# The last layer norm of a two-block transformer kernel: four out tiles, another order on POOL, and a last tile finished in two halves

### What is the reference?

```python
def layer_norm_2(x, g, b):
    # mean and variance over the 1024 features, then y = (x - mean) * rsqrt(var + 1e-5) * g + b
...
    for i in range(DEPTH_2):
...
        h = layer_norm_2(DEEPNORM_ALPHA * h + gate[:, None, :] * y, ln_g[i], ln_b[i])
...
    return h
```

### Which lines change?

There are four out tiles in place of two, at another place in SBUF, each with a semaphore of its own, so a tile's buffer is needed again only four tiles later. On POOL, the addition for tile t comes right after the power for tile t + 1, from tile 0 on; before, the additions for tiles 0 and 1 came behind the powers of tiles 2 and 3, and the addition for tile 2 ahead of the power for tile 4. The first addition now stands between the power for tile 1 and the last split of a weight unit. For the last tile POOL has no addition: VectorE multiplies and adds one half of the features, then the other, and SyncE stores each half when it is done.

```diff
--- before.py
+++ after.py
@@ -65,6 +65,7 @@
 MODS = tuple([(ch, k) for ch in order for k in range(KT)] for order in MOD_ORDER)
 MOD_SLOTS = 4
 ROW_SLOTS = 2
+OUT_SLOTS = 4
 LN_TILES = (list(range(8)), [0, 1, 2, 3, 8, 9, 4, 5, 6, 7], list(range(8)))
 LN0 = (0, 8, 18)
 GRID = 64
@@ -331,7 +332,7 @@
     u_tmp = sb("u_tmp", [P, MOD_SLOTS, HALF], offset=after_u)
     x_hat = sb("x_hat", [P, 2, D], offset=after_u + 8192)
     res = sb("res", [P, 2, TC], offset=after_u + 16384)
-    out_tile = sb("out_tile", [P, 2, D], offset=after_u + 32768)
+    out_tile = sb("out_tile", [P, OUT_SLOTS, D], offset=after_u + 49152)
     g_row = sb("g_row", [P, D], offset=after_u + 40960)
     b_row = sb("b_row", [P, D], offset=after_u + 45056)
 
@@ -428,8 +429,8 @@
     pv_done, gate_ready, gated = sem("pv_done"), sem("gate_ready"), sem("gated")
     y_stored, y_loaded = sem("y_stored"), [sem(f"y_loaded{k}") for k in range(STAGED)]
     y_hi_done, y_split = sem("y_hi_done"), sem("y_split")
-    out_scaled, out_ready = sem("out_scaled"), sem("out_ready")
-    out_stored = [sem("out_stored0"), sem("out_stored1")]
+    out_scaled, out_ready, last_ready = sem("out_scaled"), sem("out_ready"), sem("last_ready")
+    out_stored = [sem(f"out_stored{s}") for s in range(OUT_SLOTS)]
     dve_step, pool_step = sem("dve_step"), sem("pool_step")
 
     block = ctx.enter_context(nc.Block())
@@ -580,7 +581,15 @@
         def store_out(i):
 
             sp.wait_ge(out_ready, i + 1)
-            sp.dma_start(a["out"][i], out_tile[:, i % 2, :]).then_inc(out_stored[i % 2], 16)
+            sp.dma_start(a["out"][i], out_tile[:, i % OUT_SLOTS, :]).then_inc(out_stored[i % OUT_SLOTS], 16)
+
+        def store_last():
+
+            i = S // P - 1
+            for h in range(2):
+                half = slice(h * HALF, (h + 1) * HALF)
+                sp.wait_ge(last_ready, h + 1)
+                sp.dma_start(a["out"][i, :, half], out_tile[:, i % OUT_SLOTS, half]).then_inc(out_stored[i % OUT_SLOTS], 16)
 
         def load_out(layer):
 
@@ -638,10 +647,11 @@
             sp.dma_start(dst[:, :], bass.AP(tensor=a[src].tensor, offset=0, ap=[[0, P], [1, D]])).then_inc(rows_loaded, 16)
         load_out(1)
 
-        for i in range(3, S // P):
+        for i in range(3, S // P - 1):
             store_out(i)
-        for s in range(2):
-            sp.wait_ge(out_stored[s], 16 * (S // P // 2))
+        store_last()
+        for s in range(OUT_SLOTS):
+            sp.wait_ge(out_stored[s], 16 * (S // P // OUT_SLOTS + (s == OUT_SLOTS - 1)))
         sp.wait_ge(res_stored, 16 * 5)
         sp.wait_ge(y_stored, 16 * 2 * STAGED)
     @block.gpsimd
@@ -791,24 +801,19 @@
         def add_row(t):
 
             pool.wait_ge(out_scaled, t + 1)
-            out = out_tile[:, t % 2, :]
+            out = out_tile[:, t % OUT_SLOTS, :]
             pool.tensor_tensor(out, out, b_row[:, :], ALU.add).then_inc(out_ready, 1)
 
         for n in range(BO_UNIT + W_SLOTS, BO_UNIT + KT + W_SLOTS):
             split(n)
         pool.wait_ge(rows_loaded, 16 * 2)
-        for i in range(4):
-            root(2, i)
-            if i < 2:
-                split(BO_UNIT + KT + W_SLOTS + i)
-            else:
-                add_row(i - 2)
-        add_row(2)
-        root(2, 4)
-        add_row(3)
-        for t in range(4, S // P):
-            if t + 1 < S // P:
-                root(2, t + 1)
+        root(2, 0)
+        split(BO_UNIT + KT + W_SLOTS)
+        root(2, 1)
+        add_row(0)
+        split(BO_UNIT + KT + W_SLOTS + 1)
+        for t in range(1, S // P - 1):
+            root(2, t + 1)
             add_row(t)
     @block.tensor
     def _(pe):
@@ -1444,13 +1449,19 @@
         def normalise_last(i):
 
             n, place = LN0[2] + i, i % 2
-            s = n % ROW_SLOTS
             if i == 0:
                 dve.wait_ge(rows_loaded, 16 * 2)
             dve.wait_ge(ln_norm, n + 1)
-            if i >= 2:
-                dve.wait_ge(out_stored[place], 16 * (i // 2))
-            dve.tensor_tensor(out_tile[:, place, :], x_hat[:, place, :], g_row[:, :], ALU.mult).then_inc(out_scaled, 1)
+            if i >= OUT_SLOTS:
+                dve.wait_ge(out_stored[i % OUT_SLOTS], 16)
+            out = out_tile[:, i % OUT_SLOTS, :]
+            if i < S // P - 1:
+                dve.tensor_tensor(out, x_hat[:, place, :], g_row[:, :], ALU.mult).then_inc(out_scaled, 1)
+                return
+            for h in range(2):
+                half = slice(h * HALF, (h + 1) * HALF)
+                step(dve.tensor_tensor(out[:, half], x_hat[:, place, half], g_row[:, half], ALU.mult))
+                dve.tensor_tensor(out[:, half], out[:, half], b_row[:, half], ALU.add).then_inc(last_ready, 1)
         swap = [(n + 16) % 32 for n in range(32)]
 
         def turn_rope(kind, pair):
```

### What does the profiler show before the change?

One profiled execution on the slowest core, in us unless ns is written; L12 is line 12 of the kernel. 1 busy time (PEld: TensorE's weight loads), 2 busy tenths in 40 slices (PEclk: granted clock), 3 DMA queues, 4 the chain that ended last, 5 costly groups with the idle time before them and its releaser, 6 DMA issues.

```text
span 2140.3 us, 36611 instructions
## 1 busy us (share of the span) xinstructions
PE 2016.5 (94%) x14756; PEld 1669.2 (78%) x14756; DVE 1078.3 (50%) x2172; ACT 872.7 (41%) x1632; POOL 813.8 (38%) x586
## 2 busy tenths in 40 slices
PE   7999999999989899999999899899999999999895
PEld 6878878877867778877777678778888888888774
DVE  5466457658555555445555623623433443334525
ACT  4100101100125465667666610645555555555501
POOL 3433333323346423211211225545434444444446
PEclk9999999999999999999999899999999999999997
DMA  4322332322223100000000323221121111112142
GB/s 164 136 83 87 107 98 70 128 89 74 75 89 133 57 34 21 33 33 33 33 21 24 128 88 111 74 80 49 41 60 40 43 58 50 44 47 70 60 143 113
DMA packets 48326, 156.00 MB, mean 73 GB/s; under 512 B 5280, under 2 KB 8224, under 8 KB 48032
## 3 DMA queue, kind: packets, MB, share of 16 engines
q1 hardware_dynamic: 47152, 152.40, 21.4%
q10 hardware_dynamic: 1008, 1.27, 0.2%
HBM read 132.94 MB, written 20.71 MB: 72 GB/s over the span
## 4 chain that ended last, share of the span: by engine, by line
PE 80%; DVE 8%; issue 4%; ACT 4%; POOL 2%; DMA 0%; POOLq 0%; DVEq 0%; SPq 0%; ACTq 0%
PE psum L818 22%; PE psum L819 20%; PE psum L820 20%; PE psum L993 6%; PE psum L954 6%; PE psum L970 4%; ACT logits L1193 1%; DVE logits L1525 1%; PE psum L827 1%; DVE win L1318 1%; POOL out_tile L795 1%; PE psum L920 1%; DVE prob_t L1542 1%; DVE a_raw_q L1467 1%; ACT logits L1202 0%
## 5 line engine op out<-in xcount | busy, mean ns | idle before, releaser
L818 PE MATMUL psum<-u_hi,w_hi 128*128 128x512 f32 (+1 forms) x1440 | 549.3, 381 | 12.3 <-DVE u_lo L1441 7.5
L655 POOL CAST w_hi<-w_raw 128x1024 fp32r<-128x1024 f32 x140 | 153.7, 1098 | 1023.2 <-DMA w_raw<-weights_in 1023.2
L819 PE MATMUL psum<-u_lo,w_hi 128*128 128x512 f32 (+1 forms) x1440 | 530.3, 368 | 0.0
L820 PE MATMUL psum<-u_hi,w_lo 128*128 128x512 f32 (+1 forms) x1440 | 530.3, 368 | 0.0
L657 POOL TENSOR_TENSOR w_lo<-w_raw,w_hi 128x1024 fp32r<-128x1024 f32 x140 | 351.7, 2512 | 11.2
L818 PEld LDWEIGHTS psum<-u_hi,w_hi 128*128 128x128 f32 x1440 | 276.4, 192 | 65.5 <-DVE u_lo L1441 8.1
L820 PEld LDWEIGHTS psum<-u_hi,w_lo 128*128 128x128 f32 x1440 | 276.2, 192 | 45.8
L819 PEld LDWEIGHTS psum<-u_lo,w_hi 128*128 128x128 f32 x1440 | 276.8, 192 | 39.6
L1193 ACT ACTIVATE logits<-logits,neg_max 128x640 f32<-128x640 f32 (+2 forms) x288 | 225.8, 784 | 54.9 <-DVE neg_max L1525 53.6
L1211 ACT ACTIVATE prob_t<-psum 128x320 f32<-128x320 f32 (+1 forms) x288 | 119.1, 414 | 306.6 <-PE psum L970 306.5
L1202 ACT ACTIVATE logits<-logits,row_rec 128x640 f32<-128x640 f32 (+1 forms) x288 | 217.7, 770 | 0.0
(11 more groups left out here) (143 smaller groups left out, 3047.6 us busy)
## 6 DMA issues: line engine op xcount, KB each, us to landing
w_raw<-weights_in SPq DMA_DIRECT2D x140, 512.0 KB, 3.6
w_ada<-w_ada_in SPq DMA_DIRECT2D x48, 512.0 KB, 3.5
residual<-act_buf SPq DMA_DIRECT2D x4, 2048.0 KB, 7.5
tab<-bias_tab_in SPq DMA_DIRECT2D x16, 496.5 KB
res<-residual SPq DMA_DIRECT2D x26, 256.0 KB, 3.5
act_buf<-x_t_in SPq DMA_DIRECT2D x8, 512.0 KB, 13.7
out<-out_tile SPq DMA_DIRECT2D x8, 512.0 KB, 2.6
staged<-a_y SPq DMA_DIRECT2D x6, 640.0 KB, 3.1
```

What stands on the lines that cost most here:

```text
L655: pool.tensor_copy(w_hi[:, slot, :], w_raw[:, slot, :]).then_inc(w_hi_done, 1)
L818: pe.matmul(out, wh, xh, start=first, stop=False)
L819: pe.matmul(out, wh, xl, start=False, stop=False)
L820: return pe.matmul(out, wl, xh, start=False, stop=last)
```

### How long did it take before?

| what | before |
|---|---|
| median of 3 runs | 2143.07 us (2141.67 to 2146.25) |
| the profiled execution's own time | 2142.14 us |
| its span | 2140.3 us |
| TensorE (PE) busy | 2016.5 us, 94% |
| VectorE (DVE) busy | 1078.3 us, 50% |
| POOL busy | 813.8 us, 38% |
| granted TensorE clock, mean | 0.979 |
| VectorE's multiplication by g (L1453) waiting for a store, from 2104 us on | 6.6 us in 2 waits |
| output tile from issue of its store to landing | 2.6 us |

### Faster or slower?

Change in run time: -0.29%.

| | before | after |
|---|---|---|
| median of 7 runs each | 2145.46 us (2141.67 to 2148.76) | 2137.81 us (2136.0 to 2141.84) |
| ratio | 1 | 0.9971, 95% interval 0.996 to 0.9981 |
| span of the profiled execution | 2140.3 us | 2140.0 us |
| start of the tail | 2086.11 us | 2090.94 us |
| tail, to the end of the span | 54.2 us | 49.1 us |

The kernel became faster by 0.29%, with 0.19% to 0.4% in the interval. The two spans alone would not show it: they differ by 0.3 us, because the profiled execution after the change (2141.84 us) was the slowest of its seven, while the one before (2142.14 us) was nearly as quick as the quickest run of that kernel (2141.67 us). The profile shows it once the part that the change leaves alone is cut off.

A forecast was written before the change was run, and what follows sets the result against it. The change acts only on the last 35 us, the third layer norm, a VectorE, ScalarE and POOL loop where VectorE twice waits for a store. Gains 3.7 + 1.4 + 0.3 = 5.4 us: 2143.1 - 5.4 = 2137.7 us, range 2136.0 to 2140.3.

The forecast's parts named there:

- the forecast's first question: Whole kernel: faster, same or slower, with 0.2% as the bound (2138.8 us); chances 0.66, 0.31 and 0.03.
- The last residual sum 1.5 us earlier: Before the steady loop: with four out tiles VectorE's sum starts when TensorE's products end, about 2111.3 us, 1.5 us earlier.
- The power of tile 4 earlier by 3.4 us: On POOL before the steady loop: variance at 2114.7 us, nothing ahead of the power in the new order; 3.4 us earlier.
- The addition behind it: POOL's addition for tile 3, at 2119.95 us before, hung on a multiplication that waited for a store; moves 3.4 to 4.0 us.
- A steady loop without gain or loss: After tile 3's addition POOL takes one power and one addition per tile in the same order: no gain, no loss.
- The last tile 1.4 us shorter: Last tile, 4.3 us before: four half operations of 0.6 to 0.9 us with hand-offs make 2.9, 1.4 less.
- The last store 0.3 us shorter: End of the kernel: the last store has half the bytes, perhaps 0.3 us off its 3.1 us tail.
- The last two terms: End of the kernel: 1.4 us from the last tile in halves and 0.3 us from the smaller last store.
- The way to a slower kernel: Tile 0's addition delays POOL's last weight split; TensorE's last products wait, VectorE and POOL slow each other: about 2145 us.

### Why was the prediction right in its sum, and where two terms were off?

The forecast was 2137.7 us, from a gain of 5.4 us. The measured median is 2137.81 us (ratio to the kernel before 0.9971, 95% interval 0.996 to 0.9981, which is about 4 to 9 us), and the part of the trace that the change touches became shorter by 5.13 us: from the first of the last five residual sums to the end, 54.23 us before and 49.10 us after.

That the median lies only 0.1 us from the forecast is in part luck. The forecast subtracted its gain from 2143.07 us, the median of three runs of the kernel before; over seven runs that median was 2145.46 us, and less 5.4 us it gives 2140.1. Nor does the result settle the forecast's first question: a gain beyond 0.2% had been given a chance of 0.66 and one within it 0.31, and the measured 0.29% has an interval that begins at 0.19%.

**The main cause.** 3.7 of the 5.1 us come from ending VectorE's two waits for a store, 6.6 us in sum, and the queue behind them on POOL, where two additions stood ahead of the power of tile 4. POOL's new order, with the additions of tiles 0 and 1 moved forward, does this by itself: with it alone, and still two out tiles, VectorE waits for no store and that stretch takes 50.52 us, 3.71 less than before. Adding b early is enough, since each store then lands before its buffer comes round. The rest is the last tile on VectorE, which alone shortened the stretch by 1.50 us, to 52.73; the two parts add up to 5.21 us, against 5.13 for the whole.

**The last residual sum 1.5 us earlier: held.** This is VectorE's sum ahead of the transposes of the last four tiles. It moved from 26.74 to 25.27 us into the stretch. The prediction put it down to the four out tiles; the order alone put it at the same 25.27 us, so the tiles were enough for it but not needed.

**The power of tile 4 earlier by 3.4 us: held, but with a new cost.** It started 3.35 us earlier. It then took 1.46 us instead of 0.55, since it now falls under VectorE's multiplication of tile 3. The addition behind it moved by 3.73 us all the same, inside the 3.4 to 4.0 forecast for it, because before the change it had waited 1.27 us for that multiplication. With four tiles but the old order, two additions stood ahead of this power, it started at 29.19 us, and the stretch took 51.18 us: so the order is worth 0.66 us more than the tiles, 0.56 of it where this addition starts (30.69 and 30.13 us into the stretch).

**A steady loop without gain or loss: held.** From addition to addition it is 3.81 us before (2119.95 to 2123.76) and 3.80 after (2121.05 to 2124.85).

**The last tile 1.4 us shorter: mis-sized, it was 0.9.** From VectorE's start to the end of the last operation it took 4.29 us before (2132.91 to 2137.20) and 3.39 after (2134.00 to 2137.39), where 2.9 was forecast. The step that failed took half of the 1.23 to 1.87 us of a whole multiplication for each half operation, 0.6 to 0.9 us, as if the slowing by POOL shrank with the work. It doesn't: three of the four half operations took 0.68 or 0.69 us, but the first took 1.34, and with quarters the first took 1.07 us where the next took 0.42. In all three sizes the extra time is the same 0.65 us. POOL's addition of tile 6 ended 0.78 or 0.79 us after VectorE's operation had started, and VectorE's ended 1.09, 0.56 and 0.28 us after that (for 1024, 512 and 256 elements), which is its undisturbed time of 1.22, 0.69 and 0.42 us less 0.13. So until POOL is done VectorE gets through no more than some 0.13 us of its operation, whatever its size.

The Trainium skill, page "SBUF — State Buffer", section "SBUF: two separate sides", has a rule for this: VectorE and GpSimd share one pair of ports under an exclusive lock, and of a VectorE operation with two SBUF inputs and a GpSimd operation that reads SBUF, the one that starts first holds it for the whole instruction while the other blocks fully. This case's trace agrees, in both directions: the multiplication that started at 2134.00, inside POOL's addition (2132.45 to 2134.78), took 1.34 us for 0.68 us of work, and a power of one column that started at 2123.35, inside a multiplication (2122.88 to 2124.47), took 1.53 us instead of 0.55.

**The last store 0.3 us shorter: it was 0.5.** From the end of the last operation to the end of the span it is 3.14 us before (2137.20 to 2140.34) and 2.65 after (2137.39 to 2140.04): a store of 512 KB lands 2.6 us after its issue, one of 256 KB after 2.0. These are the lines of the issues after the change, from 2126 us on (KB each, median us to landing):

```profile
out<-out_tile SPq DMA_DIRECT2D x3, 512.0 KB, 2.6
out<-out_tile SPq DMA_DIRECT2D x2, 256.0 KB, 2.0
```

Against that, cutting the tile costs two more operations on VectorE, so that halves instead of one piece shortened the stretch by only 0.34 us, from 49.44 to 49.10, and quarters lengthened it again to 49.42. These are single executions, and the time behind the last operation varies by 0.1 us among equal last stores, so the 0.3 us stand but their second digit does not.

The last two terms together were forecast at 1.7 us and came to 1.4, so the sum hardly moved. The way to a slower kernel, TensorE's last products waiting for POOL, did not open: the first addition delayed POOL's last weight split, which itself took 3.25 us against 2.40, held by a multiplication. It ended at 2109.67, and the last residual sum still came 25.27 us into the stretch, just as with the old order and four tiles.

**What stays open.** The medians differ by 7.65 us, the ratio says 6.2 us, and the changed stretch accounts for 5.1. The rest was not traced to anything. Ahead of that stretch all kernels run the same instructions, and its start scattered from 2086.1 to 2091.2 us with no relation to what had been changed (2090.9 with the whole change, 2086.6 with the same kernel but the last tile in one piece), so scatter may account for the rest; no run shows it.

### What carries over to other kernels?

When an engine waits for a buffer's store, look at what holds up the work ahead of the store before adding buffers: here moving two additions forward on the engine in between did alone what four buffers in place of two were to do. Where VectorE and POOL both work on SBUF, do not scale a slowed operation with its size: add the time until the other engine's operation ends to the undisturbed time (here that gave 0.13 us too much in each of three sizes). Cutting the last tile buys only what the last store saves, less an operation's fixed part for each cut, so halves paid 0.3 us here and quarters gave it back.

### What did the runs show of the hardware?

- An effect of 5 us in a 2140 us program was hidden in one pair of spans (2140.3 and 2140.0), while the first part of the changed stretch repeats to a few hundredths: from its start to the last residual sum it was 25.27 us with four tiles alone, with the order alone and with the whole change. Cutting the trace at the first instruction that can differ made single executions comparable.
- The scatter ahead of it goes roughly with the time that TensorE's granted clock stood at the lower of its two levels, 1.2 instead of 2.4 GHz: in sum 64.9 us of it before 2110 us in the kernel before (stretch starts at 2086.1), 68.3 us with the four tiles alone (2087.9), 75.1 us after the change (2090.9) and 78.5 us with the last tile alone (2091.2). It is not the whole story: 75.1 us with the order alone went with 2088.6, and 71.7 us went with 2086.6 where the last tile was done in one piece and with 2087.7 where it was done in quarters. Nothing here shows which is cause and which effect.
- A power of a single column on POOL, 0.55 us by itself, takes 1.5 us when it meets a VectorE multiplication of two SBUF tiles. In the steady loop that is about 1 us of each 3.80 us turn; whether it can be won back was not tried.
